# Last hidden state kept right behind the scans, and three convolution buffers instead of two

## The diff under test

keep_h goes ahead of ut in VectorE's order. XC gets a third buffer, which lies in the two buffers EXT of layer 1 (made into one tile, EXTP, for this), so step t uses XC[t % 3] and its first tap waits for gate_h and keep_h of step t - 3. The first write into EXT in layer 1 waits for that buffer's last user. Two temporary buffers of the sample group, XSR and E0, change places.

```diff
-        EXT = [sb("EXT%d" % i, [128, 31 + T], F32) for i in range(2)]
+        EXTP = sb("EXTP", [128, 2, 31 + T], F32)
+        EXT = [EXTP[:, i, :] for i in range(2)]
...
-        XC, A2M, TR, SG, TI = [pair(0), pair(1)], pair(3), [pair(4), pair(2)], [pair(5), pair(6)], pair(7)
+        XC, A2M, TR, SG, TI = [pair(0), pair(1), EXTP[:, :, 31:]], pair(3), [pair(4), pair(2)], [pair(5), pair(6)], pair(7)
...
-        XSR = WK[0:TS, 0:1024]
-        E0 = WK[:, 1024:2048].rearrange("p (c t) -> p c t", t=128)
+        XSR = WK[0:TS, 1024:2048]
+        E0 = WK[:, 0:1024].rearrange("p (c t) -> p c t", t=128)
...
-                if t >= 2 and ci == 0:
-                    e.wait_ge(pool_hg, t - 1)
-                    e.wait_ge(dve_hst, t - 1)
-                e.activation(out=XC[t % 2][:, ci, :], in_=PA[:, ci, :], func=AF.Identity, scale=vcol(c, V_CW0 + 3),
+                if t >= 3 and ci == 0:
+                    e.wait_ge(pool_hg, t - 2)
+                    e.wait_ge(dve_hst, t - 2)
+                e.activation(out=XC[t % 3][:, ci, :], in_=PA[:, ci, :], func=AF.Identity, scale=vcol(c, V_CW0 + 3),
...
                 if n >= 2:
                     e.wait_ge(dve_pl, n - 1)
                     e.wait_ge(pool_ho, n - 1)
+                else:
+                    e.wait_ge(pool_hg, NP - 1)
+                    e.wait_ge(dve_hst, NP - 1)
                 e.activation(out=EXT[ci][:, 31:31 + T], in_=PA[:, ci, :], func=AF.Copy).then_inc(act_ext, 1)
...
                 if 0 < t <= NP:
                     bterm(t - 1)
                     scan(t - 1)
+                    keep_h(t - 1)
                 for b in blocks(t)[-1:]:
                     ut(b)
-                if 0 < t <= NP:
-                    keep_h(t - 1)
                 sample_last(t)
```

More of the change, by code:

```diff
@@ L719, in vmul @@
             def vmul(t):
-                xc = XC[t % 2]
+                xc = XC[t % 3]
                 e.wait_ge(act_th, 4 * t + 4)
@@ L730, in conv @@
                         e.wait_ge(dve_conv, 4 * n + 2 - k)
-                    xc = XC[t % 2][:, ci, d:T]
+                    xc = XC[t % 3][:, ci, d:T]
                     e.scalar_tensor_tensor(out=xc, in0=PA[:, ci, 0:T - d], scalar=vcol(c, V_CW0 + k), in1=xc,
@@ L737, in conv @@
                 e.wait_ge(dve_conv, 4 * n + 3)
-                xc = XC[t % 2][:, ci, 0:3]
+                xc = XC[t % 3][:, ci, 0:3]
                 e.tensor_tensor(out=xc, in0=xc, in1=HC[:, c, :], op=ALU.add).then_inc(dve_conv, 1)
             def bterm(t):
-                xc = XC[t % 2]
+                xc = XC[t % 3]
                 e.wait_ge(act_em, t + 1)
@@ L755, in scan @@
                     c = 2 * (t % 4) + ci
-                    h = XC[t % 2][:, ci, :]
+                    h = XC[t % 3][:, ci, :]
                     e.wait_ge(act_ea, 2 * t + ci + 1)
@@ L763, in keep_h @@
                 e.wait_ge(dve_scan, 2 * t + 2)
-                h = XC[t % 2][:, :, T - 1:T]
+                h = XC[t % 3][:, :, T - 1:T]
                 e.tensor_tensor(out=HSTp[:, 2 * j:2 * j + 2, :], in0=h, in1=h, op=ALU.max).then_inc(dve_hst, 1)
@@ L1053, in cast @@
                     e.wait_ge(pe_ri, n - 1)
-                e.tensor_copy(out=XCB[:, ci, :], in_=XC[t % 2][:, ci, :]).then_inc(pool_cast, 1)
+                e.tensor_copy(out=XCB[:, ci, :], in_=XC[t % 3][:, ci, :]).then_inc(pool_cast, 1)
             def history_taps(t):
@@ L1081, in gate_h @@
                     e.wait_ge(pe_out, 4 * (t // 4) - 4)
-                e.tensor_tensor(out=HG[(t // 4) % 2][:, 2 * j:2 * j + 2, :], in0=XC[t % 2], in1=SG[t % 2],
+                e.tensor_tensor(out=HG[(t // 4) % 2][:, 2 * j:2 * j + 2, :], in0=XC[t % 3], in1=SG[t % 2],
                                 op=ALU.mult).then_inc(pool_hg, 1)
```

## What the kernel has to compute

```python
def recurrent_layer(x, conv_buf, h0, pos, g, w_in, conv_w, conv_b, w_r, b_r, w_i, b_i, lam, w_out):   # layer 0
    u = rmsnorm(x, g)
    xb, gate = jnp.split(u @ w_in, 2, axis=-1)
    xc, new_buf = causal_conv(xb, conv_buf, conv_w, conv_b)          # 4 taps
    hs, hT = rg_lru(xc, h0, pos, w_r, b_r, w_i, b_i, lam)
    y = (hs * jax.nn.silu(gate)) @ w_out
    return x + y, new_buf, hT

def rg_lru(xb, h0, pos, ...):
    r, ig = sigmoid(xb @ w_r + b_r), sigmoid(xb @ w_i + b_i)         # block-diagonal, 8 blocks of 128
    a = jnp.exp(-8.0 * r * softplus(-lam))
    bterm = sqrt(1 - a * a) * ig * xb                                # multiplier 1 at position 0
    # h_t = a_t * h_(t-1) + b_t, over the sequence; hT is the last h

def pool_layer(x, pool_buf, pos, g, w_in, w_grp, b_grp, scale, w_out):                                # layer 1
    # same frame; the branch is a causal mean over 2, 4, 8 or 16 rows, less xb, through w_grp
```

## The kernel as it stood

| | before |
|---|---|
| median of three runs | 509.46 us (508.37 to 510.22) |
| the profiled execution: time, span of its slowest core | 508.96 us, 507.4 us |
| spans of the eight cores | 501.8 to 507.4 us |
| busy: PE, VectorE (DVE), ScalarE (ACT), GpSimd (POOL) | 83%, 78%, 61%, 49% |

### Profiler output for the unedited kernel

How to read it: one execution, slowest core, us unless ns; L and a number is a source line. 1 busy time by engine, 2 the same in 40 slices (tenths; PEclk the granted TensorE clock), 3 DMA queues, 4 the chain that set the end, 5 groups by cost and what they waited for, 6 DMA issues and landing times.

```text
span 507.4 us, 8291 instructions; the slowest of 8 cores (501.8 to 507.4 us)
## 1 busy us (share of the span) xinstructions
PE 419.4 (83%) x2271; PEld 197.4 (39%) x2312; DVE 395.4 (78%) x501; ACT 307.4 (61%) x452; POOL 246.5 (49%) x305
## 2 busy tenths in 40 slices
PE   1667577798888888798878899989979999999990
PEld 1322233344333434343333364434435464444440
DVE  2857959999999999999979746867876775787655
ACT  5359789989888988889863343425725433433322
POOL 0455868866777777544476321323431631332121
PEclk9978798799999999999999999999989999999996
DMA  7999999978752333333213433622303322322185
GB/s 234 244 178 229 195 206 166 181 157 118 200 180 101 124 126 126 124 126 124 92 69 114 142 127 113 215 84 83 124 3 125 105 84 84 105 83 85 41 282 202
DMA packets 30868, 69.77 MB, mean 137 GB/s; under 512 B 2435, under 2 KB 15747, under 8 KB 30806
## 3 DMA queue, kind: packets, MB, share of 16 engines
q1 hardware_dynamic: 19350, 57.17, 33.1%
q0 software_dynamic: 11472, 12.06, 17.3%
HBM read 63.64 MB, written 18.36 MB: 162 GB/s over the span
## 4 chain that ended last, share of the span: by engine, by line
PE 42%; DVE 19%; issue 12%; ACT 11%; DMA 6%; POOL 5%; SPq 3%; DVEq 1%; ACTq 0%; POOLq 0%; another core or an unknown queue 0%
PE PG L303 12%; PE PO L470 10%; PE PA L303 9%; DVE WK L732 5%; DMA XN<-x_p 4%; ACT L552 3%; DVE WK L758 3%; POOL HG L1082 3%; PE PR L328 3%; PE PO L276 2%; DVE WK L796 2%; DVE ST L765 2%; PE PG L380 2%; ACT WK L553 2%; PE PG L373 1%
## 5 line engine op out<-in xcount | busy, mean ns | idle before, releaser
L303 PE MATMUL PG<-UT,W_in 128*128 128x512 bf16 x507 | 125.6, 396 | 12.7 <-DMA W_in<-a_w_in 5.5
L303 PE MATMUL PA<-UT,W_in 128*128 128x512 bf16 x495 | 118.1, 388 | 2.7 <-DVE UT L716 1.6
L470 PE MATMUL PO<-W_out,HG 128*128 128x512 bf16 x452 | 103.1, 379 | 6.8 <-POOL HG L1082 5.6
L543 ACT ACTIVATE WK<-PG 128x1024 f32<-128x1024 f32 x32 | 32.8, 1025 | 95.3 <-PE PG L303 90.0
L303 PEld LDWEIGHTS PG<-UT,W_in 128*128 128x128 bf16 x512 | 51.1, 101 | 78.7 <-issue 23.8
L732 DVE SCALAR_TENSOR_TENSOR WK<-PA,VT,WK 128x511 f32<-128x511 f32 (+2 forms) x96 | 71.6, 746 | 11.5 <-ACT WK L534 4.5
L303 PEld LDWEIGHTS PA<-UT,W_in 128*128 128x128 bf16 x512 | 49.9, 100 | 58.5 <-issue 6.8
L470 PEld LDWEIGHTS PO<-W_out,HG 128*128 128x128 bf16 x464 | 44.2, 98 | 60.9 <-issue 11.2
L1114 POOL COPY ST<-EXT 128x15 f32<-128x15 f32 x32 | 12.0, 380 | 111.9 <-ACT EXT L574 111.9
L716 DVE TENSOR_TENSOR UT<-PO,VT 128x1024 bf16<-128x1024 bf16 x30 | 36.4, 1212 | 32.2 <-PE PO L276 32.2
L1082 POOL TENSOR_TENSOR HG<-WK 128x1024 bf16<-128x1024 f32 x16 | 37.6, 2353 | 30.9 <-DVE WK L758 30.9
(11 more groups left out here) (174 smaller groups left out, 647.5 us busy)
## 6 DMA issues: line engine op xcount, KB each, us to landing
XR<-x_p SPq DMA_DIRECT2D x34, 512.0 KB, 5.2
XN<-x_p SPq DMA_DIRECT2D x30, 512.0 KB, 4.4
x_p<-XR SPq DMA_DIRECT2D x16, 512.0 KB, 2.9
y_p<-XR SPq DMA_DIRECT2D x16, 512.0 KB, 2.9
W_in<-b_w_in POOLq DMA_DIRECT2D x4, 1024.0 KB, 16.6
W_in<-a_w_in POOLq DMA_DIRECT2D x2, 1024.0 KB, 29.5
W_out<-a_w_out POOLq DMA_DIRECT2D x2, 1024.0 KB, 34.5
W_out<-b_w_out POOLq DMA_DIRECT2D x2, 1024.0 KB, 14.8
```

What stands on the lines that cost most here:

```text
L303: last = e.matmul((PG if half else PA)[:, ci, :], lhsT=W_in[l][:, k, m * 128:(m + 1) * 128], rhs=ut[:, k, :], start=(k == 0), stop=(k == N ...
L470: last = e.matmul(bank[:, half, :], lhsT=hg[:, k, s * 128:(s + 1) * 128], rhs=W_out[l][:, k, half * 512:(half + 1) * 512], start=(k == 0), ...
L543: e.activation(out=SG[t % 2], in_=PG[:, :, :], func=AF.Silu).then_inc(act_sil, 1)
```

## Timing with the edit

New time over old: 0.9974, so close to no change.

| | before | after |
|---|---|---|
| median of 16 runs each | 509.48 us | 508.32 us |
| ratio after to before, with its 95% interval | | 0.9974 (0.9962 to 0.9986) |
| the profiled execution: time, span of its slowest core | 508.96 us, 507.4 us | 508.61 us, 507.1 us |
| ten iterations of layer 0, fifth to fifteenth pair of scans | 141.5 us (one core 142.1) | 139.8 us (all cores) |

The kernel became 1.3 us faster (0.7 to 1.9 us). The ratio is that of the mean times without the three slow executions (524 us and more, two before and one after), which the medians include. The two profiled executions alone would show 0.3 us: the time is that of the slowest of eight cores, and outside the stretch of the table's last row the cores scatter, so that their spans lie 5 us apart (502.2 to 507.1).

What follows compares the result with a forecast made beforehand. VectorE was taken to set the pace in layer 0; moving the stall from keep_h to vmul summed to -0.1 to +0.15 us per iteration, -1 to +2 us over about 12, giving 509.3 us, range 504.5 to 514.5 us.

Steps and rivals of the forecast that it cites:

- VectorE sets the pace in layer 0, and keep_h, the copy of two columns, is held up by gate_h: Second half of layer 0: iteration 14.14 us, VectorE hardly ever idle; keep_h takes 1.61 us, ending with gate_h.
- keep_h would start just ahead of gate_h: Layer 0, behind the scans: keep_h starts by 239.45, gate_h at 239.48; keep_h takes next to nothing instead of 1.61 us.
- The loss of 23 us: Layer 0: gate_h wins the 0.03 us race, vmul starts 1.9 us later per iteration, about 532 us; slower 0.23.
- The stall moves from keep_h to vmul; the iteration changes by -0.1 to +0.15 us: Layer 0: about 1.4 us of stall moves, vmul waiting for gate_h; over about 12 iterations -1 to +2 us.
- The first tap of the convolution, on ScalarE, starts earlier with a third buffer, but gives VectorE nothing: Layer 0: the tap starts at about 240.9 instead of 241.99, but already ends (242.77) before vmul (242.99).
- Layer 1 runs as before: Layer 1, behind layer 0: claimed to run unchanged, with no size given.
- gate_h ends when it ended before: Layer 0: gate_h takes 2.36 us to 241.84, so vmul waits until about 241.85, where it starts now.
- no change: Whole kernel: 509.3 us, no measurable change, chance of same 0.57.

## Review

### Why the prediction was right in the main and missed what moved the time

The main cause of the measured 1.3 us is the place of the third buffer. It begins 124 bytes into a tile that starts at a multiple of 64 (the sizes of all tiles that the program makes ahead of it are multiples of 64, and the tiles are taken to lie in that order), so its offset within 16 bytes differs from that of SG, the buffer of the gate and the other operand of gate_h, the multiplication of h with the gate on GpSimd. This multiplication then takes 2.00 us instead of 2.35. In the order of layer 0 VectorE can go on with vmul, its first instruction of the next iteration, only when gate_h is done, so each step with this buffer saves 0.35 us. In ten iterations of layer 0, from the fifth to the fifteenth pair of scans, there are three such steps: 1.05 us of the 1.75 us by which these ten became shorter (141.5 to 139.8). The same third buffer put at a multiple of 64 bytes gave 2.35 us again, and the ten iterations took 140.8 us. In the old kernel, displacing SG by 4 bytes (and the buffers behind it with it), without the move and without the third buffer, made all gate_h 2.00 us and the kernel 504.3 us against 507.5. In the time itself the split shows less sharply: with the third buffer alone the kernel took 506.7 us against 507.5 (ratio 0.9974, 0.9953 to 0.9995), with the move alone 507.4 (0.9988, 0.9969 to 1.0007), with the move and the third buffer at a multiple of 64 bytes 509.2 (1.0016, 0.9991 to 1.0040).

Point by point:

- *VectorE sets the pace in layer 0, and keep_h, the copy of two columns, is held up by gate_h.* Right. Every 0.35 us that gate_h became shorter shortened the iteration by 0.35 us (14.14 to 13.79). The Trainium skill (SBUF — State Buffer, section "SBUF: two separate sides") says that VectorE instructions with two SBUF inputs and GpSimd instructions take one port pair as an exclusive lock, for the whole instruction. By that rule the trace agrees: keep_h of two columns took 1.61 us under gate_h, and 0.16 ahead of it.
- *keep_h would start just ahead of gate_h.* Right, with more room than forecast: it started 0.10 us behind the scans' end (236.47 to 236.57), gate_h 0.27 us behind it, as before. The loss of 23 us, which was to follow if gate_h started first, stayed away.
- *The stall moves from keep_h to vmul; the iteration changes by -0.1 to +0.15 us.* Right: vmul went from 1.21 to 2.29 us, and the ordinary iteration from 14.14 to 14.07 us.
- *The first tap of the convolution, on ScalarE, starts earlier with a third buffer, but gives VectorE nothing.* Right for the order of before: with the third buffer alone the ordinary iterations stayed at 14.14 us. With keep_h moved it is not quite nothing: the move alone gave 14.10 to 14.12, both together 14.07, since the tap of a two-buffer kernel waits for gate_h and ends only 0.15 us ahead of vmul's end; that this is the reason is read from the rows, and not tried by itself.
- *Layer 1 runs as before.* Not quite: in the profiled executions the first 16 matmuls of the output projection behind the last scans took 3.61 us on all eight cores before, and 5.2 to 5.3 us on four of them after, where the granted clock had fallen to half. That takes back a part of what layer 0 gained; why the clock fell on these cores is open.
- *gate_h ends when it ended before.* This is the step that failed. The sum took gate_h's 2.36 us for a constant of the instruction, though the change gives it an operand at another address in each third iteration. It measured 2.00 us there. The term left out is 0.35 us times five steps, at most 1.75 us in all; the reordering, which the sum did contain, came to 0.07 us an iteration, 0.7 us in ten.

So the forecast of 509.3 us and "no change" was near the measured 508.3, but the larger part of the small gain came from a term that it did not have. The number held because this term is small beside the range of 5 us to either side, not because the forecast had seen to it: with every gate_h short, as with SG displaced by 4 bytes, the same omission would have cost over 3 us. The ten iterations add up: 141.5 us; move and third buffer without displacement 140.8; with displacement 139.8. The iteration behind them, after another step with the third buffer, fell from 15.34 to 14.91 us, which makes 2.2 us at the last scans of layer 0. What is left at the end is 1.3 us with an interval of 0.7 to 1.9, so some of the 2.2 is lost elsewhere; the slower matmuls are the one loss that the rows show.

### What to carry to other kernels

When an instruction's operand moves to another buffer, its duration is a term to check, not a constant: compare the group's mean by buffer in the profile. Where an engine waited for another's instruction here, moving the first victim ahead only passed the wait on to the next instruction that needed the same thing (0.07 us gained an iteration); shortening the instruction that held it up paid (0.35 us). A displacement of 4 bytes between the two operands of one GpSimd multiplication gave 0.7% here (0.5 to 1.0%), more than twice the reordering and the extra buffer together. The displacement together with the moved keep_h was not run.

### What the runs showed of the hardware that was not expected

GpSimd's multiplication of two float32 operands of 1024 columns into bfloat16 took 2.35 to 2.36 us where both operands have the same offset within 16 bytes (displacements of 0, 16, 32 and 64 bytes), and 2.00 us where they have not (4, 8, and 12 with 8). Whether it is the difference of the two, or one operand off a multiple of 16 bytes by itself, was not separated: in each fast case one operand lay at a multiple of 16 and the other did not. It did not matter which of the two that was: XC was off with the third buffer, SG in the displaced kernels. For an instruction with one operand the place made no difference: GpSimd's cast of XC to bfloat16 took 0.61 us from the third buffer (mean of 10) and from the other two (mean of 22). a_squared multiplies a tile with itself and writes float32, and took 1.89 us, so equal offsets do not make every such multiplication slow. A duration recorded on GpSimd need not be exact, but VectorE's rows show the same 0.35 us: held up by gate_h, vmul took 1.93 us instead of 2.29, and keep_h 1.25 instead of 1.62.

The Trainium skill (GPSIMD Engine Reference, section "Instruction dispatch") says that the two operands take turns at one read port and calls about 2.5 cycles per element the floor for a two-input operation. With the clock of 1.2 GHz that the same page of the Trainium skill gives (section "Specifications") that is an estimate of 2.13 us for 1024 elements; the displaced gate_h took 2.00 us and a_squared 1.89 by their records, below it, so here the measurement decides.
